# The end of a decoder step: x turned into rows, root by token, and a product with a scaled identity in place of a full-width normalisation

## The chip, the cores and the metric

The kernel runs on one core of a Trainium2 chip. The metric is the device time of one execution, in microseconds (us); lower is better. All data are float32. PE is TensorE, DVE VectorE, ACT ScalarE, POOL GpSimd, SP the engine that issues most DMAs.

## The reference

One inference step of a one-layer hybrid decoder for 520 tokens (512 of a prompt, 8 samples) and 1024 features: a norm, a token mixer of three branches, a norm, a mixture of 16 experts of which each token takes two, and a final norm. Only the end matters here:

```python
def rms_norm(x, g):
    y = x32 * lax.rsqrt(jnp.mean(x32 * x32, axis=-1, keepdims=True) + RMS_EPS)
    return (y * g.astype(jnp.float32)).astype(x.dtype)
...
            x = x + mix
            x = x + hier_moe(rms_norm(x, norm_ffn_g[l]), ...)
        return (rms_norm(x, norm_final_g), ...)
```

So the last stage computes, for each token, x plus the weighted outputs of its two experts, then the root mean square over 1024 features, and multiplies by its reciprocal and by a gain for each feature.

## The kernel before, in words

The kernel has one instruction list for each engine, with semaphores written out by hand; each engine runs its list strictly in the order written. A small helper, `step` (Chain, around line 145), lets an engine wait for its own last instruction before it issues the next.

x is kept transposed: the tile X is [128 features, 8 chunks k, 520 tokens]. The expert stage works in rows. 16 tiles of 128 token slots are gathered, multiplied and scaled (on ACT L928 for the low half of the features, on DVE L1464 for the high half) and stored to a DRAM tensor `y_rows` of 2048 rows of 4 KB, by SP (L549). ACT, DVE and PE end their part of it with the last tile.

The end then goes by five blocks j of 104 tokens (TB = 104, N_TB = 5):

- POOL waits for the last stores and issues ten indirect gathers (L684), two for each block: the token's first expert row into HS[j] (in the tiles TWICE and AUX), the second into SECOND[j] (in BIG). Each is 104 rows of 4 KB.
- DVE (L1489) adds HS[j] + SECOND[j] when both are in (`both_in[j]`), then, one block later (`add_block`, L1472), adds the turned sum to X, in two halves of four chunks, straight from PSUM.
- PE (L1959) turns HS[j] back into features by tokens, eight transposes into two PSUM banks, and one block later (`squares`, L1948) multiplies a matrix of ones with the squares, so that PSUM holds the sum over all features in every partition.
- ACT (L943) squares the block of X into H for that product, and at the end takes the root over all 520 tokens (L948), in two pieces.
- DVE then (`rms_vector`, L710 and L712) takes one reciprocal of 128x520, and eight scalings, one for each chunk: x times gain times reciprocal into H.
- SP (L553) stores H two chunks at a time, four DMAs of 520 KB, with 4160 contiguous bytes for each partition.

What sets the order here is the order of the lists, nothing else: there is no planner. Scratch for the new rows lies in regions of BIG and WORK that nothing uses after the last tile.

Other lines that the steps below name: L1887 is the transpose of 128-column blocks of tokens in the expert stage, L907 the copies of 104x512 from PSUM on ACT, L1433 and L1359 small operations of the routing, L832 an Exp with a sum over its row, L430 a load of cache pages.

Of the kernel before, what the change touches and what calls it, by code (L numbers as in the profile page):

```python
# [14 lines left out]
P = 128  # L15
D = 1024
KD = D // P
# [133 lines left out]
def build(nc, io):  # L151
    ctx = ExitStack()
    with ctx:
# [151 lines left out]
        SECOND = [BIG[0:TB, 1024 * j:1024 * j + 1024] for j in range(N_TB)]  # L305
        HOT_P = WF[0:TB, 0:10 * P].rearrange("p (c j n) -> p c j n", c=2, j=N_TB)
# [81 lines left out]
        y_ready, y_stored = sem("y_ready"), [sem("y_stored0"), sem("y_stored1")]  # L388
        both_in = [sem(f"both_in{j}") for j in range(N_TB)]
# [44 lines left out]
        def _(sp):  # L434
# [116 lines left out]
            for k in range(0, KD, 2):  # L551
                sp.wait_ge(norm_ready, 2 * KD + k + 2)
                sp.dma_start(io["o_yT"][:, k:k + 2, :], H[:, k:k + 2, :]).then_inc(y_out, 16)  # L553
            sp.wait_ge(y_out, KD // 2 * 16)
# [161 lines left out]
        def _(act):  # L716
# [224 lines left out]
            for j in range(N_TB):  # L941
                act.wait_ge(x_ready, j + 1)
                act.activation(H[:, :, TB * j:TB * j + TB], X[:, :, TB * j:TB * j + TB], ACT.Square)\  # L943
                    .then_inc(sq_ready, 1)
            for c in range(2):
                act.wait_ge(ms_ready, 3 + c)
                a, b = (0, 416) if c == 0 else (416, T)
                act.activation(rstd[:, a:b], bank[4 + c][:, 0:b - a], ACT.Sqrt, bias=epsb[:], scale=1.0 / D)\  # L948
                    .then_inc(rms_ready, 1)

        @block.vector
        def _(dve):
# [514 lines left out]
            def add_block(j):  # L1467

                for half in range(2):
                    dve.wait_ge(half_turned, 2 * N_TB + 2 * j + half + 1)  # L1470
                    x = X[:, 4 * half:4 * half + 4, TB * j:TB * j + TB]
                    mm = dve.tensor_tensor(x, x, bank[2 * (j % 2) + half][:, 0:4 * TB]  # L1472
                                           .rearrange("p (k t) -> p k t", k=4), ALU.add)
                mm.then_inc(x_ready, 1)
# [12 lines left out]
            for j in range(N_TB):  # L1487
                dve.wait_ge(both_in[j], 32)
                dve.tensor_tensor(HS[j], HS[j], SECOND[j], ALU.add).then_inc(sum_ready, 1)  # L1489
                if j >= 1:  # L1490
                    add_block(j - 1)
            add_block(N_TB - 1)
            rms_vector(dve, step, 2, lambda k: X[:, k, :], lambda k: H[:, k, :])

        @block.tensor
        def _(pe):
# [447 lines left out]
            def squares(j):  # L1944

                pe.wait_ge(sq_ready, 2 * KD + j + 1)
                for k in range(KD):
                    mm = pe.matmul(bank[4 if j < 4 else 5][:, TB * (j % 4):TB * (j % 4) + TB], ones[:],  # L1948
                                   H[:, k, TB * j:TB * j + TB], start=(k == 0), stop=(k == KD - 1))
                if j >= 3:  # L1950
                    mm.then_inc(ms_ready, 1)

            pe.wait_ge(y_ready, 2 * N_TILES)
            for j in range(N_TB):
                pe.wait_ge(sum_ready, j + 1)
                if j >= 2:
                    pe.wait_ge(x_ready, j - 1)
                for k in range(KD):
                    mm = pe.transpose(bank[2 * (j % 2) + k // 4][:, (k % 4) * TB:(k % 4) * TB + TB],  # L1959
                                      HS[j][:, k * P:(k + 1) * P], identity[0:TB, 0:TB])  # L1960
                    if k % 4 == 3:
                        mm.then_inc(half_turned, 1)
                if j >= 1:
                    squares(j - 1)
            squares(N_TB - 1)
# [107 lines left out]
```

## Time and profile before

| | us |
|---|---|
| median of 3 runs | 1062.93 (1062.5 to 1064.68) |
| the profiled execution | 1068.06 |
| its span in the profile | 1066.4 |
| PE busy in the span | 955.9 (90%) |
| DVE busy | 587.6 (55%) |
| ACT busy | 253.1 (24%) |
| POOL busy | 263.4 (25%) |
| share of PE, DVE, DMA in the chain that ended last | 65%, 22%, 5% |

The span is the time from the first to the last recorded instruction or DMA of the one profiled execution; its own time of 1068.06 holds a little around it. Busy shares average over all stages; the stage that the change touches is the last 47 us, from about 1020 to 1066.4. Times in the trace count from the start of the span. "PEclk" is the granted clock of TensorE, 1.0 for 2.4 GHz and 0.5 for 1.2 GHz.

### The profile page before, as it was taken

What the parts mean: (1) busy time and instruction counts of PE and PEld (TensorE: products, weight loads), DVE (VectorE), ACT (ScalarE), POOL (GpSimd) and SP (SyncE); (2) the same over time, 40 slices, a digit from 0 to 9 for tenths busy, and PEclk for the clock granted to TensorE, in tenths of its full rate; (3) what the DMA queues carried; (4) which work ended last, traced back from release to release, by engine and by line L of the source; (5) the groups of instructions that cost most, each with busy time, mean ns of one, the idle gap of its engine ahead of it and who ended that gap; (6) DMA issues with size and microseconds to landing.
All of it is one profiled execution on the core that took longest, in us unless ns stands there. A gap on an engine that the chain in (4) does not pass through costs nothing.

```text
span 1066.4 us, 14223 instructions
## 1 busy us (share of the span) xinstructions
PE 955.9 (90%) x5008; PEld 657.1 (62%) x5008; DVE 587.6 (55%) x992; ACT 253.1 (24%) x561; POOL 263.4 (25%) x285
## 2 busy tenths in 40 slices
PE   4999999998698999899999969989972999999935
PEld 3777776754565666688888858868842333333314
DVE  2697699798655777498999950001155112111116
ACT  3111210222446666222112112100120111111102
POOL 3020074500334441013235503210002222222130
PEclk8999998996799999799999989989985899999967
DMA  8332121110547877125222603362111599999664
GB/s 322 118 105 93 46 73 40 60 62 1 163 137 239 258 219 256 55 69 211 97 72 63 243 21 96 135 285 80 39 39 60 181 327 343 343 336 331 214 153 127
DMA packets 57265, 162.95 MB, mean 153 GB/s; under 512 B 14364, under 2 KB 33325, under 8 KB 51957
## 3 DMA queue, kind: packets, MB, share of 16 engines
q1 hardware_dynamic: 41685, 130.39, 35.4%
q0 software_dynamic: 15520, 31.79, 9.9%
q8 instruction: 35, 0.57, 0.2%
q14 instruction: 25, 0.20, 0.1%
HBM read 197.46 MB, written 18.58 MB: 203 GB/s over the span
## 4 chain that ended last, share of the span: by engine, by line
PE 65%; DVE 22%; DMA 5%; issue 4%; SPq 2%; ACT 1%; POOL 1%; DVEq 0%; POOLq 0%; ACTq 0%
PE bank L1510 11%; PE bank L1902 11%; PE bank L1755 6%; PE bank L1831 5%; PE bank L1928 5%; DVE BIG L1201 5%; PE bank L1703 5%; DVE BIG L1197 3%; PE bank L1764 3%; PE bank L1522 2%; PE bank L1648 2%; DMA BIG<-in_w_o 2%; DVE BIG L1182 2%; DVE WORK L1183 2%; PE bank L1658 2%
## 5 line engine op out<-in xcount | busy, mean ns | idle before, releaser
L1755 PE MATMUL bank<-H,BIG 128*128 128x260 f32 x768 | 175.5, 387 | 1.2 <-ACT AUX L865 1.2
L1510 PE MATMUL bank<-H,BIG 128*128 128x260 f32 x704 | 161.6, 391 | 6.8 <-DVE H L712 6.8
L1755 PEld LDWEIGHTS bank<-H,BIG 128*128 128x128 f32 x768 | 147.5, 193 | 25.2 <-issue 1.4
L1510 PEld LDWEIGHTS bank<-H,BIG 128*128 128x128 f32 x704 | 136.0, 195 | 37.5 <-issue 16.4
L1902 PE MATMUL bank<-BIG,H 128*64 (+1 forms) x512 | 114.7, 601 | 1.8 <-issue 1.8
L430 POOL DMA_DIRECT2D BIG<-in_cmp x128 | 69.6, 544 | 129.0 <-issue 95.7
L1902 PEld LDWEIGHTS bank<-BIG,H 128*64 128x64 f32 x512 | 37.1, 139 | 75.9 <-issue 75.9
L1310 DVE TENSOR_TENSOR BIG<-BIG,bank 128x260 f32 x16 | 6.1, 421 | 132.1 <-PE bank L1831 132.1
L1764 PE MATMUL bank<-BIG 128*128 128x260 f32 x320 | 76.5, 391 | 2.1 <-DVEq L1300 1.3
L1703 PE MATMUL bank<-BIG,AUX 128*64 128x256 f32 x512 | 70.8, 399 | 3.2 <-DMA BIG<-in_cmp 3.2
L1764 PEld LDWEIGHTS bank<-BIG 128*128 128x128 f32 x320 | 62.2, 195 | 12.5 <-DVEq L1300 1.4
L1831 PE MATMUL bank<-WORK,BIG 128*128 128x260 f32 x256 | 58.5, 393 | 4.9 <-DMA BIG<-in_w_o 4.9
L620 POOL TENSOR_TENSOR AUX<-AUX 128x520 f32<-128x520 f32 x16 | 34.0, 2128 | 114.1 <-ACT AUX L871 114.1
L1458 DVE COPY BIG<-bank 128x256 f32<-128x256 f32 x16 | 6.8, 424 | 98.3 <-PE bank L1913 98.3
L1928 PE MATMUL bank<-BIG 128*64 (+1 forms) x256 | 58.5, 598 | 1.7 <-DVE BIG L1458 1.1
L1831 PEld LDWEIGHTS bank<-WORK,BIG 128*128 128x128 f32 x256 | 50.1, 196 | 13.4 <-issue 5.3
L1201 DVE TENSOR_TENSOR BIG<-BIG 128x2048 f32<-128x2048 f32 (+4 forms) x40 | 51.1, 1278 | 1.4
L865 ACT ACTIVATE AUX<-bank 128x260 f32<-128x260 f32 x48 | 16.0, 384 | 130.3 <-PE bank L1755 130.2
L1703 PEld LDWEIGHTS bank<-BIG,AUX 128*64 128x64 f32 x512 | 34.0, 141 | 18.6 <-issue 6.4
L638 POOL DMA_INDIRECT H<-h_rows,token_i x16 | 15.9, 994 | 114.4 <-DVEq L1438 109.6
L618 POOL TENSOR_TENSOR WORK<-AUX 128x520 f32 x8 | 18.5, 2313 | 103.7 <-ACT AUX L871 103.7
L1464 DVE TENSOR_SCALAR WORK<-bank,WORK 128x512 f32<-128x512 f32 x16 | 12.0, 750 | 48.2 <-PE bank L1928 48.2
(399 smaller groups left out, 1395.8 us busy)
## 6 DMA issues: line engine op xcount, KB each, us to landing
BIG<-in_w_gu SPq DMA_DIRECT2D x16, 2048.0 KB, 9.1
BIG<-in_cmp POOLq DMA_DIRECT2D x128, 128.0 KB, 3.6
BIG<-in_cmp SPq DMA_DIRECT2D x128, 128.0 KB, 3.4
BIG<-in_w_d SPq DMA_DIRECT2D x16, 1024.0 KB
BIG<-in_w_m SPq DMA_DIRECT2D x24, 512.0 KB, 3.5
BIG<-in_w_z SPq DMA_DIRECT2D x22, 512.0 KB, 3.3
y_rows<-WORK SPq DMA_DIRECT2D x16, 512.0 KB
o_win<-BIG SPq DMA_DIRECT2D x2, 2048.0 KB, 9.3
```

Source lines behind the costliest of these rows:

```text
L430: engine.dma_start(CMP[:, b, g * 256:g * 256 + 256], io["cmp"][bass.ds(at, 1)].rearrange("o p n -> p (o n)")).then_inc(arrived, 16)
L620: pool.tensor_tensor(SG[:, b], SG[:, b], BB[:, b], ALU.mult).then_inc(pool_step, 1)
L1182: step(dve.tensor_tensor(P3, KV[br][0], QR[:, m].unsqueeze(1).broadcast_to([P, SELB, HD]), ALU.mult))
L1197: step(dve.tensor_tensor(P3, KV[br][1], SE[:, br, m].unsqueeze(2).broadcast_to([P, SELB, HD]), ALU.mult))
L1201: step(dve.tensor_tensor(P3[:, 0:keys], P3[:, 0:keys], P3[:, keys:2 * keys], ALU.add))
L1510: mm = pe.matmul(bank[2 * (t % 2) + c][:, 0:HALF], W_RING[:, t % 2, k, :], H[:, k, a:b], start=(k == 0), stop=(k == KD - 1))
L1703: mm = pe.matmul(bank[6 + b][v * HD:v * HD + HD, 0:2 * NCB], w1[:, v, r, :], page[b][:, :, v, :, r, :].rearrange("p g h c -> p h g c"), st ...
L1755: mm = pe.matmul(bank[c][:, 0:HALF], W_RING[:, b, k, :], H[:, k, lo:hi_], start=(k == 0), stop=(k == KD - 1))
L1764: mm = pe.matmul(bank[2 + c][:, 0:HALF], WB[:, b, k, :], Z[:, y0 + k, lo:hi_], start=(k == 0), stop=(k == nk - 1))
L1831: mm = pe.matmul(bank[2 * b + c][:, 0:HALF], W_RING[:, b, k, :], M[:, k, lo:hi_], start=(k == 0), stop=(k == KD - 1))
L1902: mm = pe.matmul(bank[2 + i % 2][r, :].rearrange("p (w f) -> p w f", w=2), XT[i % 2][:, k * P + r.start:k * P + r.stop], w[:, :, k, :], st ...
L1928: mm = pe.matmul(bank[5 + half][r, :], ACTT[i % 2][:, f * P + r.start:f * P + r.stop], w[:, f, 512 * half:512 * half + 512], start=(f == 0 ...
```

## The change

After the last expert tile PE turns the five blocks of X into rows XR[j] (104 tokens by 1024), copied from PSUM by ACT (low half) and DVE (high half). DVE adds the two gathered rows and then adds them to XR[j]. ACT squares XR[j] with a sum along the row, and takes the root of the one column of sums. DVE takes the reciprocal of that column and multiplies it into an identity matrix, DG. PE multiplies XR[j] by DG, which turns the rows back and scales each token, and DVE multiplies by the gains from PSUM into H. SP stores each half of each block, ten DMAs of 208 KB, with runs of 104 tokens, 416 bytes.

```diff
--- before.py
+++ after.py
@@ -303,6 +303,9 @@
         HS = [TWICE[0:TB, 1024 * j:1024 * j + 1024] for j in range(3)] + [AUX[0:TB, 1024 * j:1024 * j + 1024]
                                                                          for j in range(2)]
         SECOND = [BIG[0:TB, 1024 * j:1024 * j + 1024] for j in range(N_TB)]
+        XR = [BIG[0:TB, STAGE_AT[2] + 1024 * j:STAGE_AT[2] + 1024 * j + 1024] for j in range(N_TB)]
+        DG = [LATE[0:TB, 128 * j:128 * j + TB] for j in range(2)]
+        sum_sq, rstd_rows = small[0:TB, 227:232], small[0:TB, 232:237]
         HOT_P = WF[0:TB, 0:10 * P].rearrange("p (c j n) -> p c j n", c=2, j=N_TB)
         HOT_T = WF[0:TB, 1280:1600].rearrange("p (c j w n) -> p c j w n", c=2, j=N_TB, w=2)
         HOT = [WF[0:TB, 1600 + 160 * j:1760 + 160 * j].rearrange("p (c j n) -> p c j n", c=2, j=N_TB) for j in range(2)]
@@ -386,6 +389,7 @@
         gu_done, silu_ready, act_ready, at_done, at_ready, dn_done = (
             sem(n) for n in ("gu_done", "silu_ready", "act_ready", "at_done", "at_ready", "dn_done"))
         y_ready, y_stored = sem("y_ready"), [sem("y_stored0"), sem("y_stored1")]
+        xr_high = sem("xr_high")
         both_in = [sem(f"both_in{j}") for j in range(N_TB)]
         sum_ready, x_ready = sem("sum_ready"), sem("x_ready")
         y_out = sem("y_out")
@@ -548,10 +552,12 @@
                 sp.wait_ge(y_ready, 2 * i + 2)
                 sp.dma_start(y_rows.rearrange("(p t) n -> p t n", t=N_TILES)[:, i, :], Y[i % 2])\
                     .then_inc(y_stored[i % 2], 16)
-            for k in range(0, KD, 2):
-                sp.wait_ge(norm_ready, 2 * KD + k + 2)
-                sp.dma_start(io["o_yT"][:, k:k + 2, :], H[:, k:k + 2, :]).then_inc(y_out, 16)
-            sp.wait_ge(y_out, KD // 2 * 16)
+            for j in range(N_TB):
+                for half in range(2):
+                    sp.wait_ge(norm_ready, 2 * KD + 2 * j + half + 1)
+                    part = (slice(None), slice(4 * half, 4 * half + 4), slice(TB * j, TB * j + TB))
+                    sp.dma_start(io["o_yT"][part], H[part]).then_inc(y_out, 16)
+            sp.wait_ge(y_out, 2 * N_TB * 16)
             sp.wait_ge(stored, N_STORED * 16)
 
         @block.gpsimd
@@ -939,13 +945,13 @@
                 y_low_copy(i)
 
             for j in range(N_TB):
-                act.wait_ge(x_ready, j + 1)
-                act.activation(H[:, :, TB * j:TB * j + TB], X[:, :, TB * j:TB * j + TB], ACT.Square)\
-                    .then_inc(sq_ready, 1)
-            for c in range(2):
-                act.wait_ge(ms_ready, 3 + c)
-                a, b = (0, 416) if c == 0 else (416, T)
-                act.activation(rstd[:, a:b], bank[4 + c][:, 0:b - a], ACT.Sqrt, bias=epsb[:], scale=1.0 / D)\
+                act.wait_ge(half_turned, 2 * N_TB + 2 * j + 1)
+                act.activation(XR[j][:, 0:512], bank[2 * (j % 2)][0:TB, :], ACT.Copy).then_inc(hs_copied, 1)
+            for j in range(N_TB):
+                act.wait_ge(sum_ready, j + 1)
+                act.activation(SECOND[j], XR[j], ACT.Square, accum_out=sum_sq[:, j:j + 1]).then_inc(sq_ready, 1)
+                act.wait_ge(sq_ready, 2 * KD + j + 1)
+                act.activation(rstd_rows[:, j:j + 1], sum_sq[:, j:j + 1], ACT.Sqrt, bias=epsb[0:TB], scale=1.0 / D)\
                     .then_inc(rms_ready, 1)
 
         @block.vector
@@ -1464,14 +1470,27 @@
                 dve.tensor_scalar(Y[i % 2][:, 512:1024], bank[6][:, :], wslot[:, i:i + 1], None,
                                   ALU.mult).then_inc(y_ready, 1)
 
-            def add_block(j):
-
+            def sums(j):
+                dve.wait_ge(both_in[j], 32)
+                step(dve.tensor_tensor(HS[j], HS[j], SECOND[j], ALU.add))
+                dve.wait_ge(hs_copied, 2 * N_TB + j + 1)
+                dve.tensor_tensor(XR[j], XR[j], HS[j], ALU.add).then_inc(sum_ready, 1)
+
+            def scale_rows(j):
+                dve.wait_ge(rms_ready, 4 + j + 1)
+                step(dve.reciprocal(rstd_rows[:, j:j + 1], rstd_rows[:, j:j + 1]))
+                if j >= 2:
+                    dve.wait_ge(half_turned, 4 * N_TB + 2 * (j - 1))
+                dve.tensor_scalar(DG[j % 2], identity[0:TB, 0:TB], rstd_rows[:, j:j + 1], None, ALU.mult)\
+                    .then_inc(x_ready, 1)
+
+            def gain_block(j):
                 for half in range(2):
-                    dve.wait_ge(half_turned, 2 * N_TB + 2 * j + half + 1)
-                    x = X[:, 4 * half:4 * half + 4, TB * j:TB * j + TB]
-                    mm = dve.tensor_tensor(x, x, bank[2 * (j % 2) + half][:, 0:4 * TB]
-                                           .rearrange("p (k t) -> p k t", k=4), ALU.add)
-                mm.then_inc(x_ready, 1)
+                    dve.wait_ge(half_turned, 4 * N_TB + 2 * j + half + 1)
+                    dve.tensor_tensor(H[:, 4 * half:4 * half + 4, TB * j:TB * j + TB],
+                                      bank[4 + 2 * (j % 2) + half][:, 0:4 * TB].rearrange("p (k t) -> p k t", k=4),
+                                      gains[:, 2, 4 * half:4 * half + 4].unsqueeze(2).broadcast_to([P, 4, TB]),
+                                      ALU.mult).then_inc(norm_ready, 1)
 
             xt_high_copy(0)
             up_mul(0)
@@ -1485,12 +1504,15 @@
                 y_high_copy(i)
 
             for j in range(N_TB):
-                dve.wait_ge(both_in[j], 32)
-                dve.tensor_tensor(HS[j], HS[j], SECOND[j], ALU.add).then_inc(sum_ready, 1)
+                dve.wait_ge(half_turned, 2 * N_TB + 2 * j + 2)
+                dve.tensor_copy(XR[j][:, 512:1024], bank[2 * (j % 2) + 1][0:TB, :]).then_inc(xr_high, 1)
+            for j in range(N_TB):
+                sums(j)
                 if j >= 1:
-                    add_block(j - 1)
-            add_block(N_TB - 1)
-            rms_vector(dve, step, 2, lambda k: X[:, k, :], lambda k: H[:, k, :])
+                    scale_rows(j - 1)
+                    gain_block(j - 1)
+            scale_rows(N_TB - 1)
+            gain_block(N_TB - 1)
 
         @block.tensor
         def _(pe):
@@ -1941,28 +1963,25 @@
                     tokens_turn(i + 2)
                 down(i)
 
-            def squares(j):
-
-                pe.wait_ge(sq_ready, 2 * KD + j + 1)
-                for k in range(KD):
-                    mm = pe.matmul(bank[4 if j < 4 else 5][:, TB * (j % 4):TB * (j % 4) + TB], ones[:],
-                                   H[:, k, TB * j:TB * j + TB], start=(k == 0), stop=(k == KD - 1))
-                if j >= 3:
-                    mm.then_inc(ms_ready, 1)
-
             pe.wait_ge(y_ready, 2 * N_TILES)
             for j in range(N_TB):
-                pe.wait_ge(sum_ready, j + 1)
                 if j >= 2:
-                    pe.wait_ge(x_ready, j - 1)
+                    pe.wait_ge(hs_copied, 2 * N_TB + j - 1)
+                    pe.wait_ge(xr_high, j - 1)
                 for k in range(KD):
-                    mm = pe.transpose(bank[2 * (j % 2) + k // 4][:, (k % 4) * TB:(k % 4) * TB + TB],
-                                      HS[j][:, k * P:(k + 1) * P], identity[0:TB, 0:TB])
+                    mm = pe.transpose(bank[2 * (j % 2) + k // 4][0:TB, (k % 4) * P:(k % 4) * P + P],
+                                      X[:, k, TB * j:TB * j + TB], identity)
                     if k % 4 == 3:
                         mm.then_inc(half_turned, 1)
-                if j >= 1:
-                    squares(j - 1)
-            squares(N_TB - 1)
+            for j in range(N_TB):
+                pe.wait_ge(x_ready, j + 1)
+                if j >= 2:
+                    pe.wait_ge(norm_ready, 2 * KD + 2 * (j - 1))
+                for k in range(KD):
+                    mm = pe.matmul(bank[4 + 2 * (j % 2) + k // 4][:, (k % 4) * TB:(k % 4) * TB + TB],
+                                   XR[j][:, k * P:(k + 1) * P], DG[j % 2], start=True, stop=True)
+                    if k % 4 == 3:
+                        mm.then_inc(half_turned, 1)
 
 
 # ---- launch ----
```

## Rows read from the trace of the kernel before

**Rows 1.** The chain that ended last, from 1010 us: start us, us, what.

```profile
1036.08 10.87 DMA BIG<-y_rows,addr_i
...
1049.22 0.91 ACT H L943
...
1050.17 3.83 PE bank L1948 x32
...
1054.03 0.36 ACT rstd L948
...
1054.41 3.42 DVE rstd L710
...
1059.28 4.03 DVE H L712 x6
```

**Rows 2.** Timeline, DVE: start, us, line, out<-in, count [idle before <-releaser].

```profile
1019.45 0.75 DVE L1464 TENSOR_SCALAR WORK<-bank,WORK 128x512 f32<-128x512 f32 x1 [3.99 <-PE bank L1928]
...
1031.14 1.23 DVE L1489 TENSOR_TENSOR TWICE<-TWICE,BIG 104x1024 f32<-104x1024 f32 x1 [10.94 <-DMA BIG<-y_rows,addr_i]
...
1036.66 1.23 DVE L1489 TENSOR_TENSOR TWICE<-TWICE,BIG 104x1024 f32<-104x1024 f32 x1 [4.30 <-DMA BIG<-y_rows,addr_i]
...
1040.05 1.23 DVE L1489 TENSOR_TENSOR TWICE<-TWICE,BIG 104x1024 f32<-104x1024 f32 x1 [1.17 <-DMA BIG<-y_rows,addr_i]
...
1044.09 1.23 DVE L1489 TENSOR_TENSOR AUX<-AUX,BIG 104x1024 f32<-104x1024 f32 x1 [1.82 <-DMA BIG<-y_rows,addr_i]
...
1046.97 1.23 DVE L1489 TENSOR_TENSOR AUX<-AUX,BIG 104x1024 f32<-104x1024 f32 x1 [0.66 <-DMA BIG<-y_rows,addr_i]
```

**Rows 3.** Timeline, turns and copies of earlier stages.

```profile
798.03 2.04 ACT L907 ACTIVATE AUX<-bank 104x512 f32<-104x512 f32 x4
...
824.95 1.94 PE L1887 MATMUL bank<-cst,H 128*128 128x128 f32 x8 [6.73 <-issue]
```

**Rows 4.** Windows: stretch, us, PE, PEld, DVE, ACT, POOL busy, PEclk, DMA share, GB/s.

```profile
1031.00:1036.60 5.60, 1.62 (x8) 1.33 (x8) 1.23 (x1) 0.00 (x0) 4.38 (x5) 0.50 1.01 198
1036.60:1040.00 3.40, 1.78 (x9) 1.47 (x9) 2.22 (x3) 0.90 (x1) 0.45 (x1) 0.50 1.04 235
1040.00:1044.00 4.00, 4.00 (x23) 4.00 (x24) 2.22 (x3) 0.90 (x1) 0.00 (x0) 0.56 1.04 212
```

**Rows 5.** Queries of single lines (ns min/median/max), and small operations from the timeline.

```profile
L943 ACT ACTIVATE H<-BIG x5: 897/897/898, 1038.9 to 1050.8; 128x832 f32<-128x832 f32 x5
...
L832 ACT ACTIVATION_READ_ACCUMULATOR WORK<-WORK,nmax x64: 185/187/203, 289.1 to 428.9; 128x1 f32 x64
...
L1472 DVE TENSOR_TENSOR BIG<-BIG,bank x10: 579/580/589, 1037.8 to 1050.2; 128x416 f32<-128x416 f32 x10
...
L1359 DVE RECIPROCAL small<-small x1: 187/187/187, 800.9 to 800.9; 104x5 f32<-104x5 f32 x1
...
817.24 0.23 DVE L1433 TENSOR_SCALAR WORK<-WORK,cst 128x16 f32<-128x16 f32 x1
...
1051.75 1.28 ACT L948 ACT_TABLE_LOAD   x1
```

**Rows 6.** Timeline, PE: squares of a block (L1948).

```profile
1039.86 3.75 PE L1948 MATMUL bank<-H,ones 128*128 128x104 f32 x16 [0.28 <-ACT H L943]
...
1044.17 1.95 PE L1948 MATMUL bank<-H,ones 128*128 128x104 f32 x16
```

**Rows 7.** DMA view of 1059 to 1066.4 us, then of 340 to 360.

```profile
q1 hardware_dynamic: 576, 2.13, 71.0%
...
o_yT<-H SPq DMA_DIRECT2D x4, 520.0 KB, 2.7
...
q1 hardware_dynamic: 2874, 2.62, 42.2%
q0 software_dynamic: 904, 2.48, 39.7%
```

**Rows 8.** Timeline, POOL: the first gather issue for block 3.

```profile
1031.35 1.86 POOL L684 DMA_INDIRECT AUX<-y_rows,addr_i x1 [0.30 <-issue]
```

## The prediction

> **What bounds the kernel now.** I read three views: the chain that ended last, the timelines of DVE and PE after the last expert tile, and the windows by stage. In the chain [rows 1] the last 43 us are: the ten gathers of y_rows, whose last one lands 10.87 us after its issue; one add of rows; two adds into X; a Square; 32 squares matmuls; Sqrt; a full-width reciprocal of 3.42 us; eight scalings; a store. All five sums of rows on DVE wait for a gather [rows 2]: at 1031.14, 1036.66, 1040.05, 1044.09 and 1046.97. DVE ends at 1063.31 (1059.28 + 4.03) [rows 1], so the span's end, 1066.4, is 3.1 us behind DVE's last result. What the change can save is therefore what lies behind the last landing, 1046.9: some 16.4 us of arithmetic and the 3.1 us tail. What I look for is whether the new work per block fits between two landings (5.5, 3.4, 4.0 and 2.9 us apart). Now a block costs DVE 1.23 + 1.08 us, so it does.
>
> **Added: x into rows.** PE turns five blocks of x once the last tile's output is copied, at about 1020.2 (the copy of 0.75 from 1019.45 [rows 2]). Eight 128-column turns took at most 1.94 us (the low clock), and a copy of half a block takes 0.51 on ACT (2.04 for four) [rows 3] and at most 0.75 on DVE (the row of 1019.45 reads as many columns from PSUM). At worst that is 1020.3 + 5 x 1.94 + 0.75 = 1030.8, before the first landing at 1031.1. DVE idles there for 10.94 us [rows 2], and PE and ACT have nothing in their lists, so I cost it at 0. If the cover failed, the next one is 5 us: block 1 lands only at 1036.66, and the new path starts with it.
>
> **Added: a second sum.** sums(j) adds both gathered rows, waits for itself, and adds to XR: 1.23 + 0.03 + 1.23 = 2.49 us on DVE in place of 1.23. The order written is sums(0), sums(1), scale and gain 0, sums(2), scale and gain 1, and so on. So DVE is free for block 0 at 1036.66 + 2.49 = 1039.15.
>
> **Moved: squares and root, to ACT.** Square over 104 x 1024 with a sum: 128x832 took 0.897; 192 more columns at about 0.9/832 us each give 1.10; reading the accumulator 0.19; a small Sqrt at most 0.36 (128x104 [rows 1]); the first one a table load of 1.28 [rows 5]. Some 1.65 us after the sum, 2.9 with the load. Scale(j) comes a whole block later, so this is hidden: for block 4 the cover is scale and gain 3, about 5 us. Nothing here shows a Square behind a Sqrt without a load between; if Square needed one of its own, ACT would take 1.28 + 1.29 + 1.28 + 0.36 = 4.2 us, still under 5. PE's squares (3.83 us behind the last block, of 80 MATMULs), the 3.42 reciprocal and the eight scalings (4.03 for six) go [rows 1].
>
> **Added: scale and gain, a ping-pong.** DVE's reciprocal of one column 0.19 (that of five columns); 0.03 between steps; the diagonal, a 104x104 TENSOR_SCALAR by a column: bounds 0.23 (128x16 by a column) and 0.58 (128x416 from PSUM), and I take 0.26, near the first, since the size and the form are nearer to it [rows 5]; handoff 0.05 (0.04 from ACT's Square to PE [rows 1]). Then PE multiplies: eight products, 16 matmuls with 104 moving columns, the squares' shape, in 3.75 us at the low clock and 1.95 at the high one [rows 6]. DVE waits, does the first half's gain meanwhile, and the second half's at the end: handoff 0.1 (0.03 at the squares' end, 1054.00 to 1054.03 [rows 1]; a little more, since the ends of matmuls are modelled), 128x416 from PSUM 0.58 [rows 5], 0.03. Sum: 0.53 + L + 0.71 = 1.24 + L, where L is PE's burst. PE cannot run ahead, since each diagonal is issued by DVE behind the gain of the block before; and DVE cannot sum the next block meanwhile, since the gain's wait stands before it in DVE's order. This is the step on which everything hangs: a block costs DVE 2.49 + 1.24 + L, 7.5 us at L = 3.75 and 5.7 at 1.95. Both are above every later landing distance, so **DVE with PE in series becomes the bound and the gathers leave the path after block 1.**
>
> DVE ends at 1039.15 + 3 x (3.73 + L) + 2 x (1.24 + L) = 1052.8 + 5 L. That is 1071.6 at L = 3.75 everywhere and 1062.6 at 1.95 everywhere, against 1063.3 now.
>
> **Which L.** The rows: TensorE was granted 0.50, the 1.2 GHz level, in the stretches where it was busy 1.62 of 5.60 us and 1.78 of 3.40; it rose to 2.4 GHz at about 1043.4, after being busy all of 4.00 us [rows 4, 6]; it was high again in the next squares, at 1.95 a block. The new PE is idle for some 4 us before block 0, then is busy 3.75 and idle 3.7 in turn; only between blocks 3 and 4 is the gap 1.2. That is nearest to the first two rows, so I take 3.75 five times; the bounds are 1.95 and 3.75 for each burst. The Trainium skill, "TensorE: Matmul & The Clock Gate", section "HAM oscillation — how this bites in real kernels", speaks against the change: matmuls in short bursts with waits between them fall back to the low clock and start every burst cold. By that rule the sum is the one with five low bursts; by the high rows of this trace alone it would be 9.0 us less.
>
> **Tail.** Now each of four stores has 520 KB, landing in 2.7 us; they keep the 16 engines busy 71% of 7.4 us, so 1.3 us each, and 1.8 us of the 3.1 is latency and issue. A new store has 208 KB in 512 runs of 416 B. By bytes alone it would move in 0.5 us; by the packets of the cache pages (2874 + 904 packets in 42.2% + 39.7% of 20 us on 16 engines, so 0.07 us each, of 1.3 KB on average) in 512 x 0.07 / 16 = 2.2 [rows 7]. Tail 2.3 to 4.0; I take 3.1, as now. Ten stores instead of four are far apart, and SP has nothing else to do. The first stores meet gathers 3 and 4 on the DMA engines, but those have up to 7 us of slack by then.
>
> **POOL.** One gather issue, at 1031.35, took 1.86 us and ended 0.84 behind the sum of rows that ran beside it [rows 2, 8]. Two sums in a row may hold it for 1.3 us longer. It is the seventh issue, the first for block 3, which has slack; those for block 1 are the third and fourth, before any sum. Cost 0; if block 1 were hit, 1.3 us.
>
> **The sum.** Against the profiled execution: end 1071.6 + 3.1 = 1074.7 in place of 1066.4, so +8.3 us. That execution took 1068.06 in all, 5.1 us over the median of the runs, with work that I take as the same; I add the 8.3 to the median 1062.93: 1071.2.
>
> **Rivals.** Some 0.2% (2.1 us) is what a measurement can tell from no change.
> - *Clock high throughout (the other side).* PE's clock stays at 2.4 GHz, or rises in the first burst, since the x turns keep PE busy until about 1028. Price per burst 1.8 us. All five: 1062.6 + 3.1 = 1065.7, a gain of 0.7; with the short tail 1.5. It is not slower from 8.3 / 1.8 = 4.6 high bursts on, and within 0.2% from 3.4. For: from 1043.4 on a block of squares took 1.95 [rows 6]. Against: those were continuous. Around 1062.2; chance 0.10. Somewhat over 0.2% faster needs block 1 to land over half a microsecond earlier too: 0.05.
> - *Two or three high bursts.* +2.9 to +4.7, so 1065.8 to 1067.6: chance 0.15. One is near: block 3's burst and block 4's are 1.2 us apart (+6.5).
> - *Small runs in the store.* The stores move slower than 2.2 us each. At 3.7 (two per 7.5 us) they just queue; up to there the tail grows to 5.5, so +10.7, 1073.6. Chance 0.10. The Trainium skill, "DMA: Bandwidth & Descriptors", section "Specifications", wants 512 B or more for line rate and says that below this the engine reads, modifies and writes. No row of this trace shows a store of such runs.
> - *The last landing sets the end*, with two blocks of scale and gain behind it: 1046.97 + 2.49 + 2 x (1.24 + 1.95) + 3.1 = 1058.9. It needs blocks 0 to 2 done between 1039.15 and 1046.97, and their DVE work without any PE is 8.7 us: it is excluded.
> - *It doesn't remove what it says.* It does: reciprocal, scalings and squares go. Only the table load could multiply, hidden as above except at the high clock (+1.0).
>
> **How the numbers follow.** Five low bursts or one high: 0.60, forecast 1071.2. With two or three high 0.15, slow stores 0.10: slower by over 0.2% 0.85. High throughout: within 0.2% 0.10; faster 0.05. The range leaves out the high-clock cases below 1065.5 and reaches up to the bound of the slow stores with small operations mis-sized by 0.2 us a block: 1065.5 to 1074.5.
>
> **What would show it.** Right: DVE's sums of blocks 2 to 4 released by DVE's own order and not by a DMA, starting at about 1044.1, 1051.6 and 1059.1; PE bursts of 3.75 at clock 0.50; DVE waiting for PE in the gains 3.75 us a block; ACT's Square off the chain. Wrong: sums of blocks 3 and 4 waiting for gathers, bursts near 1.95, a gap between the last gain and the end well off 3.1 us, or table loads that DVE waits for.

## The result, and the profile after

| | before | changed |
|---|---|---|
| median, us | 1064.68 (1062.5 to 1072.2, 9 runs) | 1071.31 (1069.93 to 1074.82, 9 runs) |
| ratio to before | | 1.0058, 95% interval 1.0039 to 1.0078 |
| profiled execution, us | 1068.06 | 1069.95 |
| its span, us | 1066.4 | 1067.9 |

The change makes the kernel 0.4 to 0.8% slower; run again as e8 below, 0.2 to 0.7%. The forecast was 1071.2, a plus of 8.3 us; the medians are 6.6 apart. The two profiled spans differ by 1.5 only, and this has to be settled first. The timeline of POOL, DVE and PE in the changed kernel shows the first gather's issue, the sums of rows and a burst of PE (the later blocks have the same form):

```profile
1017.71 0.99 POOL L690 DMA_INDIRECT TWICE<-y_rows,addr_i  x1 [18.99 <-issue]
...
1031.46 1.23 DVE L1475 TENSOR_TENSOR TWICE<-TWICE,BIG 104x1024 f32<-104x1024 f32 x1 [3.30 <-DMA BIG<-y_rows,addr_i]
1032.72 1.22 DVE L1477 TENSOR_TENSOR BIG<-BIG,TWICE 104x1024 f32<-104x1024 f32 x1
1033.86 0.15 DVE L1481 RECIPROCAL small<-small 104x1 f32<-104x1 f32 x1
...
1034.05 0.27 DVE L1484 TENSOR_SCALAR WORK<-cst,small 104x104 f32<-104x104 f32 x1
1034.38 3.74 PE L1981 MATMUL bank<-WORK,BIG 104*128 104x104 f32 x16 [15.13 <-DVE WORK L1484]
...
1036.45 0.59 DVE L1490 TENSOR_TENSOR H<-bank,gains 128x416 f32<-128x416 f32 x1 [2.13 <-PE bank L1981]
...
1038.16 0.59 DVE L1490 TENSOR_TENSOR H<-bank,gains 128x416 f32<-128x416 f32 x1 [1.12 <-PE bank L1981]
1038.67 1.22 DVE L1475 TENSOR_TENSOR TWICE<-TWICE,BIG 104x1024 f32<-104x1024 f32 x1
...
1045.87 1.22 DVE L1475 TENSOR_TENSOR AUX<-AUX,BIG 104x1024 f32<-104x1024 f32 x1
```

This execution came to the end stage some 5 us earlier than the one of before: block 1 landed at 1031.46, there at 1036.66 [rows 2]. In the profiles of all the kernels told of here the first gather is issued anywhere from 1017.7 to 1027.1 us, though the code ahead of it is the same. So I measure each profile **from the sum that block 1's landing releases to the end of the span**: before 1066.4 - 1036.66 = 29.7 us, changed 1067.9 - 1031.46 = 36.4. That is +6.7, the size of the difference of the medians.

The rows say where it went. The sum of block 1 waits for a DMA, as in [rows 2]. From 1038.67 on the sums carry no wait at all: the rows had landed, and DVE came late, by its own order. One block is sum, add, reciprocal, identity, PE's burst of 3.74, the second half of the gain: 7.20 us from sum to sum (1038.67 to 1045.87). The windows of the changed kernel (columns as in [rows 4]) show the two engines taking turns:

```profile
1034.40:1038.20 3.80, 3.72 (x16) 3.47 (x16) 0.63 (x2) 1.02 (x3) 0.00 (x0) 0.50 1.04 203
1038.20:1041.50 3.30, 0.00 (x0) 0.00 (x0) 3.23 (x5) 0.33 (x1) 0.00 (x0) 0.50 1.05 201
1041.50:1045.40 3.90, 3.74 (x16) 3.49 (x16) 0.66 (x3) 1.12 (x3) 0.00 (x0) 0.50 0.31 71
1045.40:1048.70 3.30, 0.00 (x0) 0.00 (x0) 3.23 (x5) 0.33 (x1) 0.00 (x0) 0.50 0.41 112
```

In the first and third stretch PE is full and DVE nearly idle, in the others DVE is full and PE stands still. The granted clock is 0.50 throughout. The DMA share, over 1.0 until 1041.5, is 0.31 in the third stretch; windows of half a microsecond show 0.11 from 1043.0 to 1043.5 and 0.00 from there to 1044.2. So from about 1043.5 on every gathered row is in SBUF, and the kernel still needs 24 us.

The waits view from 1030 us on names the same wait in both directions (for whom, for what, us in total, times, longest):

```profile
...
PE bank L1981 <- DVE WORK L1484: 26.6, 5, 15.1
ACT BIG L952 <- DVE BIG L1477: 20.2, 4, 5.7
DVE H L1490 <- PE bank L1981: 16.2, 10, 2.1
DVE TWICE L1475 <- DMA BIG<-y_rows,addr_i: 3.3, 1, 3.3
```

### The profile page after: what moved, and what is told of

It is laid out like the page before. It is cut to its first block, busy times and chain, and to the rows that moved or that the text cites. A ratio compares the mean times of both kernels' runs of the same rounds, so it can differ in the third digit from the quotient of the medians.

```text
span 1067.9 us, 14263 instructions
## 1 busy us (share of the span) xinstructions
PE 955.7 (89%) x5008; PEld 659.8 (62%) x5008; DVE 590.2 (55%) x1003; ACT 257.8 (24%) x574; POOL 261.8 (25%) x285
## 4 chain that ended last, share of the span: by engine, by line
PE 64%; DVE 24%; DMA 5%; issue 4%; SPq 2%; ACT 1%; POOL 0%; DVEq 0%; POOLq 0%; ACTq 0%
PE bank L1532 11%; PE bank L1924 11%; PE bank L1777 6%; PE bank L1853 5%; PE bank L1950 5%; DVE BIG L1207 5%; PE bank L1725 4%; DVE BIG L1203 3%; PE bank L1786 3%; PE bank L1981 2%; PE bank L1670 2%; DMA BIG<-in_w_o 2%; DVE BIG L1188 2%; DVE WORK L1189 2%; PE bank L1680 2%
## 5 line engine op out<-in xcount | busy, mean ns | idle before, releaser
L1777 PEld LDWEIGHTS bank<-H,BIG 128*128 128x128 f32 x768 | 147.3, 192 | 25.5 <-issue 1.7
L1981 PE MATMUL bank<-WORK,BIG 104*128 104x104 f32 x80 | 18.7, 429 | 26.6 <-DVE WORK L1484 26.6
L624 POOL TENSOR_TENSOR WORK<-AUX 128x520 f32 x8 | 16.1, 2008 | 106.2 <-ACT AUX L877 106.2
```

Source lines behind the costliest of these rows:

```text
L1777: mm = pe.matmul(bank[c][:, 0:HALF], W_RING[:, b, k, :], H[:, k, lo:hi_], start=(k == 0), stop=(k == KD - 1))
L1981: mm = pe.matmul(bank[4 + 2 * (j % 2) + k // 4][:, (k % 4) * TB:(k % 4) * TB + TB], XR[j][:, k * P:(k + 1) * P], DG[j % 2], start=True, st ...
```

## Experiments

Every kernel is the changed one with the edit shown. Times in us; "behind block 1" is the measure above, from one profile each. The ratio takes in all executions on both sides and is not that of the two medians. The executions of before that stand beside a kernel had medians of 1064.68 (changed), 1066.6 (e1 to e4), 1066.53 (e5 to e8), 1062.97 (e9 to e11) and 1064.76 (e12), so kernels of different groups are compared by their ratios. No ratio is given for a single run.

| run | behind block 1 | median | ratio to before (interval) |
|---|---|---|---|
| before | 29.7 | | |
| changed | 36.4 | 1071.31 | 1.0058 (1.0039 to 1.0078) |
| e8 changed again | 36.4 | 1071.07 | 1.0044 (1.0022 to 1.0067) |
| e1 gains behind the next sums | 27.9 | 1065.14 | 0.9991 (0.9958 to 1.0025) |
| e2 PE kept busy | 29.1 | 1066.78 | 0.9995 (0.9965 to 1.0026) |
| e3 no add of x (output lacks x) | 31.4 | 1065.9 | 1.0003 (0.9978 to 1.0027) |
| e4 stores in long runs | 36.0 | 1074.49 | 1.0079 (1.0050 to 1.0107) |
| e5 scale first | 25.1 | 1061.79 | 0.9955 (0.9931 to 0.9979) |
| e6 scale first, PE busy | 26.2 | 1058.43 | 0.9927 (0.9898 to 0.9956) |
| e7 sum as rows land | 24.7 | 1057.3 | 0.9918 (0.9890 to 0.9947) |
| e9 dense operand (output is sums over a block) | 25.9 | one run, 1063.5 | |
| e10 128 rows | 21.4 | one run, 1056.55 | |
| e11 root, then scale | not comparable | 1063.07 | 0.9970 (0.9944 to 0.9997) |
| e12 changed, 128 rows | 36.4 | 1071.95 | 1.0063 (1.0041 to 1.0085) |

e7 adds the rows one at a time; its 24.7 counts from the wait for block 1's second gather (1058.6 - 1033.90).

### e1: is it DVE's order?

```diff
                 sums(j)
+                if j >= 2:
+                    gain_block(j - 2)
                 if j >= 1:
                     scale_rows(j - 1)
-                    gain_block(j - 1)
             scale_rows(N_TB - 1)
+            gain_block(N_TB - 2)
             gain_block(N_TB - 1)
```

> The changed kernel with DVE's order alone changed: the gains of a block stand behind the sums of the block two further on, and the scaled identities of blocks 3 and 4 are both made before the gains of block 3. Series theory (DVE stands still while PE multiplies, 3.74 us a block at the low clock, because the gain's wait stands ahead of the next sums): a block costs DVE about 4.2 us in place of 7.2, the last two bursts of PE run back to back, and the end comes about 8 us earlier than in the changed kernel: some 28 us behind the landing of block 1 in place of 36.4, and 1 to 2 us under the kernel before. Rival (something else paces the end: the DMA engines, ACT's squares and roots, or the small stores): the gap between blocks stays near 7.2 us and the gain is under 2 us.

Measured: 1066.6 - 1038.75 = 27.9, 8.5 less than the changed kernel, with no instruction added or taken away. The sums of blocks 2 and 3 wait for their landings again (0.63 and 0.61 us). PE's bursts in its timeline:

```profile
1041.67 3.74 PE L1983 MATMUL bank<-WORK,BIG 104*128 104x104 f32 x16 [13.03 <-DVE WORK L1484]
1046.48 3.74 PE L1983 MATMUL bank<-WORK,BIG 104*128 104x104 f32 x16 [1.06 <-DVE WORK L1484]
1051.29 3.74 PE L1983 MATMUL bank<-WORK,BIG 104*128 104x104 f32 x16 [1.06 <-DVE WORK L1484]
```

The bursts stand 4.8 us apart and not 7.2; PE still waits 1.06 us each time, for a scaled identity that stands behind the gains of an earlier block. The order of DVE's list is shown to be the cause of the stall. Over whole runs the interval (0.9958 to 1.0025) can't tell this kernel from before, but it lies under that of the changed kernel (1.0039 to 1.0078) and touches only the edge of its repeat's (e8, 1.0022 to 1.0067).

### e2: and the length of the burst?

```diff
+            def keep_busy(n):
+                for _ in range(n):
+                    pe.matmul(bank[0][:, 0:TB], ones[:], cst[:, 0:TB], start=True, stop=True)
+            pe.wait_ge(hs_copied, 3 * N_TB)
+            pe.wait_ge(xr_high, N_TB)
+            pe.wait_ge(sum_ready, 1)
+            keep_busy(16)
             for j in range(N_TB):
+                if 1 <= j <= 3:
+                    keep_busy(12)
                 pe.wait_ge(x_ready, j + 1)
```

> The changed kernel with products that nobody reads put between PE's bursts (16 of 104 columns after the first sum, 12 behind each of the bursts of blocks 0 to 2). Clock theory: the granted clock rises before or in block 0's burst and stays high, the bursts of scaling take 1.95 us and not 3.74, so five bursts give 9.0 us back and the end comes 27.4 us behind the landing of block 1 (36.4 in the changed kernel). Rival: the clock does not rise, or the bursts are not what DVE waits for; then the time stays or grows by up to 2 us a block, since 12 such products take 5.6 us at the low clock.

Measured: 1067.5 - 1038.38 = 29.1. PE's timeline has the unread products (L1978) and the bursts (L1991):

```profile
1036.23 6.60 PE L1978 MATMUL bank<-cst,ones 128*128 128x104 f32 x32 [9.06 <-DVE BIG L1477]
1042.67 1.95 PE L1991 MATMUL bank<-WORK,BIG 104*128 104x104 f32 x16
1044.45 2.84 PE L1978 MATMUL bank<-cst,ones 128*128 128x104 f32 x24
1048.07 2.03 PE L1991 MATMUL bank<-WORK,BIG 104*128 104x104 f32 x16 [0.78 <-DVE WORK L1484]
```

All five bursts took 1.95 to 2.03. The sixteen products held block 0's burst back, to 1042.67, when its identity was ready at about 1041.3. So 36.4 - 5 x 1.73 + 1.4 = 29.1: every microsecond of the bursts is on the path, as the series theory wants. The expectation of 27.4 missed the 1.4 of delay and 0.3 in the bursts.

### e3: DVE's share of the series

```diff
-                step(dve.tensor_tensor(HS[j], HS[j], SECOND[j], ALU.add))
                 dve.wait_ge(hs_copied, 2 * N_TB + j + 1)
-                dve.tensor_tensor(XR[j], XR[j], HS[j], ALU.add).then_inc(sum_ready, 1)
+                dve.tensor_tensor(XR[j], HS[j], SECOND[j], ALU.add).then_inc(sum_ready, 1)
```

> The changed kernel without the addition of x: XR is the sum of the two gathered rows alone, so the output lacks x. One DVE instruction of 1.22 us and its wait for the first sum go from each block. Series theory: the blocks behind the landing of block 1 lose 4 x 1.25 us, so the end is 5.0 us earlier (31.4 us behind that landing). Rival (the landings pace the blocks): only the last block's 1.25 us is won.

Measured: 1063.4 - 1032.03 = 31.4, so 5.0 won, which is four adds of 1.25 and not one. In this order the landings pace nothing behind block 1.

### e4: the small stores

```diff
-                    part = (slice(None), slice(4 * half, 4 * half + 4), slice(TB * j, TB * j + TB))
-                    sp.dma_start(io["o_yT"][part], H[part]).then_inc(y_out, 16)
+                    a = 4 * TB * (2 * j + half)
+                    sp.dma_start(io["o_yT"].rearrange("p k t -> p (k t)")[:, a:a + 4 * TB], HF[:, a:a + 4 * TB])\
+                        .then_inc(y_out, 16)
```

(The gains write the same places of H, and the output is put in order of tokens outside.)

> The changed kernel with H and the output laid out block by block, so that each of the ten stores moves one run of 1664 B for each partition in place of four of 416 B. Theory that the short runs cost little: the landing of a store stays near 2.3 us and the end moves by less than 0.5 us. Rival (short runs are slow): the tail of 2.7 us behind DVE's last result shrinks by 1 us or more and so does the time.

The DMA view of the changed kernel from 1036 us on (packets, MB, share; then KB each and us to landing), and below it that of e4 from 1039 on:

```profile
q1 hardware_dynamic: 5280, 2.13, 25.9%
...
o_yT<-H SPq DMA_DIRECT2D x10, 208.0 KB, 2.3
```

```profile
q1 hardware_dynamic: 1440, 2.13, 17.7%
...
o_yT<-H SPq DMA_DIRECT2D x10, 208.0 KB, 1.9
```

With runs of 416 B a store kept all 16 engines busy for 25.9% x 31.9 / 10 = 0.83 us (213 KB, 257 GB/s), with runs of 1664 B for 17.7% x 32.2 / 10 = 0.57 (374 GB/s); before, 532 KB took 1.3 [rows 7], 409 GB/s. The landing comes 0.4 earlier and the end too: 1071.2 - 1035.19 = 36.0. The short runs cost 0.4 us, once. The ratios differ the other way (1.0079 to 1.0058), but their intervals overlap. The rule of the Trainium skill ("DMA: Bandwidth & Descriptors", "Specifications"), that line rate wants 512 B or more, agrees in the rate; here the short runs cost 0.4 us. That the engine reads, modifies and writes is shown by no run.

### e5 to e8: PE without pauses

e5 puts each identity ahead of the gains that wait for PE:

```diff
                 sums(j)
                 if j >= 1:
                     scale_rows(j - 1)
-                    gain_block(j - 1)
+                if j >= 2:
+                    gain_block(j - 2)
             scale_rows(N_TB - 1)
+            gain_block(N_TB - 2)
             gain_block(N_TB - 1)
```

e6 is e5 with `keep_busy(10)` of e2 ahead of the first burst; e7 is e6 with the add of each gathered row behind its own gather (`late_in[j]` is the semaphore of the second gather and its count before):

```diff
-                dve.wait_ge(both_in[j], 32)
-                step(dve.tensor_tensor(HS[j], HS[j], SECOND[j], ALU.add))
+                dve.wait_ge(both_in[j], 16)
                 dve.wait_ge(hs_copied, 2 * N_TB + j + 1)
-                dve.tensor_tensor(XR[j], XR[j], HS[j], ALU.add).then_inc(sum_ready, 1)
+                step(dve.tensor_tensor(XR[j], XR[j], HS[j], ALU.add))
+                dve.wait_ge(late_in[j][0], late_in[j][1] + 16)
+                dve.tensor_tensor(XR[j], XR[j], SECOND[j], ALU.add).then_inc(sum_ready, 1)
```

> The order of the first experiment, with each scaled identity made before the gains that wait for PE, so that PE's next burst can follow at once. In the first experiment PE still stood idle 1.06 us between bursts and the end came 27.9 us behind the landing of block 1. Series theory: with the idle time of PE gone the bursts of blocks 0 and 1 run back to back; if the clock rises then, bursts 2 to 4 take 1.95 us and the end comes about 23 us behind the landing of block 1; if it stays low, about 25.5. Rival (the landings or DVE's own work pace the blocks already): no change from 27.9.

> The kernel of e5 with ten products that nobody reads put on PE behind the first sum, ahead of the first burst. Clock theory: the first bursts run at the high clock too; since later blocks wait for their landings, this wins at most 1 to 2 us over e5, and nothing if e5's clock had risen by block 2. Rival: the extra products delay block 0 and cost up to 1 us.

> The kernel of e6 with one semaphore for each gather: the first gathered row is added to XR as soon as it lands, and only the add of the second waits for the second. If the last landing sets the end by now, the add of 1.22 us that leaves the path is won: about 1.2 us less than e6. If DVE's own work sets it, nothing is won.

> The changed kernel itself once more, as the base of this call on the same chip. 36.4 us from the landing of block 1 to the end, five bursts of 3.74 us at the low clock, and 5 to 8 us slower than the kernel before.

e8 gave 1072.8 - 1036.42 = 36.4 again. e5 gave 1056.8 - 1031.67 = 25.1, near the 25.5 expected for a clock that stays low. PE's timeline in e5, and two windows of it:

```profile
1034.59 3.74 PE L1983 MATMUL bank<-WORK,BIG 104*128 104x104 f32 x16 [14.31 <-DVE WORK L1484]
1038.75 14.70 PE L1983 MATMUL bank<-WORK,BIG 104*128 104x104 f32 x64 [0.42 <-DVE WORK L1484]
```

```profile
1043.00:1048.00 5.00, 4.97 (x24) 4.72 (x24) 4.60 (x9) 2.00 (x6) 0.00 (x0) 0.50 0.38 102
1048.00:1053.40 5.40, 5.40 (x26) 5.19 (x25) 1.77 (x3) 0.00 (x0) 0.00 (x0) 0.50 0.53 146
```

PE was busy without a pause for 14.7 us and was granted 1.2 GHz to the end, while in the kernel before the clock rose about 3.6 us after the first squares had begun, at 1039.86 [rows 4, 6]. So pauses alone don't explain the low clock. e6's extra products brought nothing in its profile (26.2; the first burst at 0.50 too, and DVE waited 1.77 us for block 3's landing), though its ratio lies lower than e5's; the intervals overlap, so whether it beats e5 stays unclear. e7 has the lowest ratio of the kernels with several runs, 0.8% under before, with an interval that covers most of e6's. Its profile counts from another wait, so the 1.2 us of the add are not shown apart. PE's timeline has first e6's unread products and then e7's, with e7's first two bursts:

```profile
1027.97 4.57 PE L1980 MATMUL bank<-cst,ones 128*128 128x104 f32 x20 [8.52 <-DVE BIG L1477]
```

```profile
1029.82 4.34 PE L1982 MATMUL bank<-cst,ones 128*128 128x104 f32 x20 [7.56 <-DVE BIG L1479]
...
1035.56 2.29 PE L1993 MATMUL bank<-WORK,BIG 104*128 104x104 f32 x16 [1.40 <-DVE WORK L1486]
...
1038.34 3.74 PE L1993 MATMUL bank<-WORK,BIG 104*128 104x104 f32 x16 [0.49 <-DVE WORK L1486]
```

The same twenty MATMULs of 128 rows stayed at 0.50 throughout in e6 and brought a rise at about 1033.7, near their end, in e7. There the clock held over the pause of 1.40 us and fell at about 1037.2, before the first burst of 104 rows was over, while PE was busy.

### e9, e10 and e12: what keeps the clock low

e9 puts ones in the place of the scaled identity, e10 gives the products 128 rows for blocks 0 to 3, both on e5; e12 is e10's edit on the changed kernel's own order.

```diff
-                                   XR[j][:, k * P:(k + 1) * P], DG[j % 2], start=True, stop=True)
+                                   XR[j][:, k * P:(k + 1) * P], ones[0:TB, 0:TB], start=True, stop=True)
```

(The hunks left out define the 128-row views XR_WIDE and DG_WIDE, and turn and copy 128 columns of x for blocks 0 to 3.)

```diff
...
+        ROWS = [P] * (N_TB - 1) + [TB]
...
+            step(dve.memset(LATE[96:P, 0:256], 0.0))
...
-                                   XR[j][:, k * P:(k + 1) * P], DG[j % 2], start=True, stop=True)
+                                   XR_WIDE[j][0:ROWS[j], k * P:(k + 1) * P], DG_WIDE[j % 2][0:ROWS[j]],
+                                   start=True, stop=True)
```

> The kernel of e5 with the moving operand of the scaling products, the scaled identity, replaced by a matrix of ones of the same 104 x 104 (the output is then neither turned nor scaled rows but sums over a block). e5's profile shows 64 such matmuls back to back for 14.70 us at a granted clock of 0.50, though the squares of the kernel before rose after some 4 us of them. Operand theory (a moving operand that is nearly all zeros does not count as work for the clock): the clock rises within two bursts and the later ones take 1.95 us. Row theory (104 of 128 rows in use is what keeps it low, or the weights): all stay at 3.74.

> The kernel of e5 with 128 rows in the scaling products of blocks 0 to 3: the rows above 104 of XR hold the x of the next tokens and those of the scaled identity are zero, so the result is the same. Row theory: the clock rises within two bursts and the later ones take 1.95 us. Operand theory: all bursts stay at 3.74.

> The changed kernel in its own order, with 128 rows in the scaling products of blocks 0 to 3 as in e10 (the rows above 104 of XR are the next tokens' x, those of the scaled identity are zero). The bursts then stand 3.5 us apart as in the changed kernel. Row theory (104 rows in use kept the clock low): block 0's burst stays at 3.74 or rises late, the following ones take 1.95 to 2.03, and the end comes some 29 us behind the landing of block 1 in place of 36.4, near the kernel before. Gap theory (as predicted: idle stretches between bursts keep it low): all bursts stay at 3.74 and the time is that of the changed kernel; in between, a clock that rises and falls from burst to burst.

e9: five bursts at the low clock, the last three 10.93 us without a pause. The zeros of the identity are not it.

```profile
1047.16 10.93 PE L1983 MATMUL bank<-ones,BIG 104*128 104x104 f32 x48 [0.92 <-DVE WORK L1484]
```

e10's PE timeline:

```profile
1036.38 5.61 PE L1988 MATMUL bank<-WORK,BIG 128*128 128x104 f32 x32 [14.66 <-DVE WORK L1487]
1043.63 2.03 PE L1988 MATMUL bank<-WORK,BIG 128*128 128x104 f32 x16 [1.64 <-DVE WORK L1487]
1047.40 3.82 PE L1988 MATMUL bank<-WORK,BIG 128*128 128x104 f32 x32 [1.74 <-DVE WORK L1487]
```

With 128 rows the clock rose to 2.4 GHz at about 1040 and stayed up over pauses of 1.6 and 1.7 us; 1054.8 - 1033.45 = 21.4. e12, the changed order with the same 128 rows, in its timeline and windows:

```profile
1041.47 3.74 PE L1986 MATMUL bank<-WORK,BIG 128*128 128x104 f32 x16 [3.46 <-DVE WORK L1487]
1048.67 3.74 PE L1986 MATMUL bank<-WORK,BIG 128*128 128x104 f32 x16 [3.46 <-DVE WORK L1487]
```

```profile
1041.60:1045.50 3.90, 3.62 (x16) 3.36 (x16) 0.84 (x2) 0.91 (x3) 0.00 (x0) 0.54 0.14 38
1045.50:1048.80 3.30, 0.12 (x1) 0.13 (x1) 3.05 (x5) 0.53 (x1) 0.00 (x0) 0.97 0.34 92
1048.80:1052.60 3.80, 3.62 (x16) 3.36 (x16) 0.74 (x2) 0.91 (x3) 0.00 (x0) 0.50 0.08 22
```

Here the clock did rise, at the end of block 1's burst, stayed up while PE stood still, and was down again for block 2's; the bursts of blocks 0, 2 and 3 brought no rise. No burst profited and the end came 1067.8 - 1031.36 = 36.4 behind block 1, as in the changed kernel. So there are two causes, and in the changed kernel each is enough: with pauses of 3.5 us between them bursts of 128 rows stay slow too (e12), and products of 104 rows don't bring a rise even without pauses (e5, e9). Only e10, with neither, ran fast by its own products. Each clock history is that of one profile, and e6 shows that 4.57 us of products with 128 rows can also pass without a rise; for 104 rows the two long stretches, 14.70 and 10.93 us, speak against chance. No run has a number of rows between 104 and 128.

### e11: the identity of the same block

```diff
                 sums(j)
                 if j >= 1:
-                    scale_rows(j - 1)
                     gain_block(j - 1)
-            scale_rows(N_TB - 1)
+                scale_rows(j)
             gain_block(N_TB - 1)
```

> One order further: sums(j), the gains of block j - 1, then the scaled identity of the same block j, so that no block's scaling waits for the next block's landing; with one semaphore for each gather as in e7, and no extra products. The gathers pace the blocks again: DVE's sums of blocks 1 to 4 are released by DMA, and the end comes 1.2 (add) + 1.6 (square and root) + 0.5 + 3.7 (burst) + 0.6 + 2.7 (store) = 10.4 us behind the last landing, some 22 to 24 us behind block 1's. About 2 to 4 us under e7's 1057.3 in the median. Rival (DVE's own work still sets the pace, or ACT's square and root come late and DVE waits for them in every block): no better than e7.

The rival won. e11's timeline, around its first burst and its second:

```profile
1034.14 0.29 ACT L955 ACTIVATE small<-small,epsb 104x1 f32<-104x1 f32 x1
...
1034.47 0.16 DVE L1483 RECIPROCAL small<-small 104x1 f32<-104x1 f32 x1 [2.82 <-ACT small L955]
...
1034.85 1.22 DVE L1477 TENSOR_TENSOR BIG<-BIG,TWICE 104x1024 f32<-104x1024 f32 x1
...
1039.80 3.74 PE L1982 MATMUL bank<-WORK,BIG 104*128 104x104 f32 x16 [1.06 <-DVE WORK L1486]
```

DVE waited 2.82 us for ACT's root of block 0, table load included, and went to block 1 late. After that each identity stands behind the gains of the block before, which wait for PE, so burst follows burst every 4.8 us, as in e1. No sum behind block 0 waits for a landing any more. So of the rival's two reasons DVE's own order holds for every block, and the wait for the root for block 0 alone. By the ratio e11 is 0.3% under before (0.9944 to 0.9997), though the two medians, 1063.07 and 1062.97, are as good as equal. It is no better than e7, whose interval (0.9890 to 0.9947) it touches only at the edge; against e5 (0.9931 to 0.9979) it is not told apart.

## Why the prediction was right

**The number.** That 1071.2 and 1071.31 differ by 0.1 us is luck. The forecast stood on a median of three runs, 1062.93; nine runs gave 1064.68, 1.75 us more. The plus of 8.3 us was 1.6 too large, and the two errors cancel. What the prediction earned is the direction, the bound and most of the size.

**The bound.** "DVE with PE in series becomes the bound and the gathers leave the path after block 1" is what the rows show, and e1, e2 and e3 each give back what this predicts when one part of the series goes. The sums of blocks 2 to 4 start 7.2, 14.4 and 21.6 us behind block 1's, forecast 7.4, 14.9 and 22.4.

**The sum.** From block 1's sum to the end the prediction has 1074.7 - 1036.66 = 38.0; the profile 36.4. The 1.6 are: three blocks of 7.20 in place of 7.48 (0.84), the first pair of sums 0.09, the last two blocks 0.28, the tail 2.74 in place of 3.1 (0.36). Blocks were over-sized because successive DVE operations overlap by some 0.1 us each (the gain's row lasts 0.59 and the next sum starts 0.51 behind it) and the reciprocal of one column took 0.15, not 0.19. The identity took 0.27 (0.26 taken), the burst 3.74 (3.75). DVE stood still 3.25 us in each burst (2.13 + 1.12); the 3.75 named as a sign counted the first half's gain, done meanwhile, as waiting.

**Costed at nothing.** x into rows: the last copy ends 5.7 us before block 0's sum. Square, accumulator and root take 1.06 + 0.19 + 0.29, with one table load for all five blocks, and DVE never waits for them. No gather issue of POOL in the changed profile took longer than 1.06 us. This zero belongs to that profile: the first issue for block 3 took 1.68 us in e1, 1.79 in e6 and 2.00 in e9.

**The burst.** L = 3.75 five times was right, and the reason given, pauses between bursts, is shown by e12 to be enough. It was not the whole: I took the squares' rise in the profile of before as what these products would do if they ran without pauses. They don't (e5), since they use 104 rows. The rival "clock high throughout" was therefore further off than its 0.10, and its price of 1.8 us a burst could be had only with products of 128 rows (e2, e10). The rule that the prediction cites from the Trainium skill ("TensorE: Matmul & The Clock Gate", "HAM oscillation — how this bites in real kernels"), of bursts that start cold after waits, agrees with e12's rows.

**Rivals.** Two or three high bursts did not come. Slow stores: transfer 0.83 us, between the bounds of 0.5 and 2.2, and the tail of 2.74 us is shorter than the 3.1 taken.

## What to carry to other kernels

When a chain by blocks goes back and forth between two engines, write for each engine what stands behind each wait: here one reordered list took 8.5 us from the end stage without touching an instruction, because the next block's sums no longer stood behind a wait for PE. Cost the block as the sum of both engines' parts and compare it with the distance of arrivals; busy shares show neither. And price a matmul at the clock that its own shape gets, rows included, not at that of a neighbour.

## What the runs showed of the hardware

- Products that use 104 of the 128 rows stayed at 1.2 GHz through 14.7 us without a pause (e5), also with a dense operand (10.9 us, e9); with 128 rows in the same order the clock rose within the first two bursts (e10). At a high clock they run as fast as others: 1.95 to 2.03 a burst (e2), but they did not hold it in e7: its clock fell in the first burst, which took 2.29 us, and the later ones took 3.74 or, on average, 3.64.
- A rise can be lost unused: in e12 it came with the end of a burst and was gone before the next one.
- Stores of 416-byte runs moved at 257 GB/s and landed 0.4 us later than those of 1664-byte runs.
- A gather issue of POOL takes 0.97 us, but one that began while DVE added the two gathered rows of a block (`sums`, the first add) ended no sooner than 0.84 us behind the end of that add. It took 1.86 us in before, 1.68 and 1.48 in e1, 1.79 in e6, 2.00 and 1.42 in e9 and 1.23 in e5. One that began before the add, in e2, took 0.97 beside it.
- The time at which the end stage begins differs by up to 9 us from one profiled execution to another with the same code before it; a change of some microseconds in one stage is better read from an event inside that stage.
